# Another order of work in the first stage of a decoder layer, and weights stored in blocks

### Which function is being tuned?

```python
xn = _rmsnorm(h, norm_mix)
proj = xn @ w_in            # q, fg, iv, og, ca, cg: six blocks of 512 columns
forget = lb + (1.0 - lb) * jax.nn.sigmoid(fg)
o, s_new = _hgrn2_scan(heads(silu(q)), heads(1.0 - forget), heads(iv), heads(jnp.log(forget)), s0)
o_a = (_rmsnorm(o, hgrn_out_norm) * silu(heads(og))).reshape(B, T, MIX_A)
u = ca * jax.nn.sigmoid(cg)
z = depthwise_conv31(concat([buf0, u])) + conv_dw_bias
z = layernorm_over_channels(z) * conv_ln_gain + conv_ln_bias
h = h + jnp.concatenate([o_a, silu(z)], axis=-1) @ w_out
xn2 = _rmsnorm(h, norm_ffn)
h = h + (silu(xn2 @ w_ffn_gate) * (xn2 @ w_ffn_up)) @ w_ffn_down
h = h + jax.nn.sigmoid(_rmsnorm(h, norm_ple) @ w_ple_gate) * (p_l @ w_ple_proj)
y = _rmsnorm(h, norm_final)
```

### Which lines change?

- Host and HBM layout: `w_in`, `w_out`, `w_ffn_gate`, `w_ffn_up` and `w_ple_gate` are stored in blocks of 512 columns, and inside a block each partition's 8 rows of 512 values lie in one piece; before, they were 8 rows of the matrix. The bytes moved are the same.
- TensorE: for group 0 the order is `f, q, v, og, cg`, then turns and scores, then `ca`. The convolutions of a group, the turns of its outputs and its layer-norm sums stand among the chunks of `f` and `q` of the group after; the output projection of a group stands in the next group behind `ca` and the updates. For group 3 they stand among the first units of the feed-forward stage.
- The lists of the other engines follow the same order. ScalarE runs the log-and-exponential functions of group 0 ahead of `og` and `cg`, and the reciprocal root of the layer norm with those of the group after. VectorE takes `v` out between the running sums, and subtracts the mean from `z` before it is scaled.
- `u4` holds two channel blocks instead of four; `lnsq` and `lnzb` hold four instead of two; tiles 6 and 7 of `x` have a buffer of their own; group 2 of the normalised tokens for the feed-forward stage no longer goes through HBM.

The lists of ScalarE, VectorE and GpSimd, moved in the same way, are left out here.

```diff
-IN_ORDER = ("f", "q", "og", "cg", "ca", "v")
+IN_ORDER = ("f", "q", "v", "og", "cg", "ca")
...
-    w_in = din("w_in", [D, 3072]); w_out = din("w_out", [D, D])
-    wg = din("wg", [D, DFF]); wu = din("wu", [D, DFF]); wd_d = din("wd", [DFF, D])
-    wpg_d = din("wpg", [D, D]); wpp_d = din("wpp", [256, D])
+    w_in = din("w_in", [6, 524288]); w_out = din("w_out", [2, 524288])
+    wg = din("wg", [6, 524288]); wu = din("wu", [6, 524288]); wd_d = din("wd", [DFF, D])
+    wpg_d = din("wpg", [2, 524288]); wpp_d = din("wpp", [256, D])
...
-    lnsq = at("lnsq", 107520, [128, 2, 512], BF16)
...
-    lnzb = at("lnzb", 109568, [128, 2, 512], BF16)
...
-    u4 = at("u4", HID + 8192, [128, 4, 4, 540], BF16)
+    u4 = at("u4", HID + 8192, [128, 2, 4, 540], BF16)
     cat = at("cat", HID + 16832, [128, 4, 2, 512], BF16)
+    xst_b = at("xst_b", HID + 16832, [128, 2, D], F32)
...
+    lnsq = at("lnsq", HID + 62464, [128, 4, 512], BF16)
+    lnzb = at("lnzb", HID + 66560, [128, 4, 512], BF16)
...
+    def blk(w, b, first, n):
+
+        return w[b, 1024 * first:1024 * (first + n)].rearrange("(p k n) -> p k n", p=128, k=8)
...
     def sync(e):
         def load_x(i):
-            if i >= 5:
+            if i == 5:
+                e.wait_ge(*W("xn1", 3))
+            elif i in (8, 9):
+                e.wait_ge(*W("xn1", i - 4))
+            elif i >= 10:
                 e.wait_ge(*W("xn1", i - 2))
-            e.dma_start(out=xst[:rows(i), i % 2, :], in_=xs if i == 16 else xp[tok(i), :]).then_inc(*Dm("x_in%d" % (i % 2), i))
+            e.dma_start(out=x_home(i), in_=xs if i == 16 else xp[tok(i), :]).then_inc(*Dm(x_landed(i), i))
...
             e.wait_ge(*W("u_out%d" % c, g))
-            if g:
-                e.wait_ge(*W("cv_ps", g - 1, c))
-                if c >= 2:
-                    e.wait_ge(*W("out_ps", 4 * g - 1, 1))
+            if c >= 2:
+                e.wait_ge(*W("cv_ps", g, c - 2))
+            elif g:
+                e.wait_ge(*W("cv_ps", g - 1, c + 2))
             for s in range(4):
-                e.dma_start(out=u4[32 * s:32 * s + 32, c, :, :], in_=uds[c].rearrange("(b p) x -> p b x", p=32)[:, :, s:s + 540]).then_inc(*Dm("u4_in%d" % c, g))
+                e.dma_start(out=u4[32 * s:32 * s + 32, c % 2, :, :], in_=uds[c].rearrange("(b p) x -> p b x", p=32)[:, :, s:s + 540]).then_inc(*Dm("u4_in%d" % c, g))
...
+        e.wait_ge(*W("w_cg"))
+        load_x(4)
+        load_x(5)
         e.wait_ge(*W("w_ca"))
+        load_x(6)
+        load_x(7)
...
             load_u4(g, 1)
             store_u(g, 3)
...
+            if g == 0:
+                load_x(8)
+                load_x(9)
+                load_u4(g, 2)
+                load_u4(g, 3)
+                load_x(10)
+                load_x(11)
+                continue
...
+            if g == 2:
+                load_x2(0, "v")
+                load_x2(1, "og")
...
-        for name in ("og", "cg", "ca", "v"):
+        for name in ("v", "og", "cg", "ca"):
             load_in(name)
-        for j in range(2):
-            e.dma_start(out=wout[:, j, :, :], in_=ksrc(w_out, 512 * j, 512)).then_inc(*Dm("w_out%d" % j))
...
+                    e.dma_start(out=wout[:, j, :, :], in_=blk(w_out, j, 0, 512)).then_inc(*Dm("w_out%d" % j))
+            if g < 3:
+                u_tail(g)
...
-                e.tensor_copy(out=u[:, :, 0:30], in_=u[:, :, 512:542]).then_inc(*N("u_tail", g))
-            for i in range(4 * g, 4 * g + 4):
-                rstd_o(i)
-            layer_norm(g, 2)
+            z_scaled(g, 2)
+            z_scaled(g, 3)
             if g < 2:
-                rstd(0, 4 * g + 8, W("ss0", 4 * g + 8))
...
@@ -741,19 +766,15 @@
                     e.wait_ge(*W("Sb", g, c))
                     ins = e.matmul(bk[:, hs], lhsT=qk[:, h, 0, sl], rhs=ks[:, h, 1, sl], start=False, stop=True)
             ins.then_inc(*N("o_ps", g, c))
-            B.drop(("o", g, c))
 
         def ln_stat(g, c):
-            if c == 0 and g == 0:
-                bank(("ln1", g), "mr", g)
+            if c == 0:
+                bank(("ln1", g), "z_sub", g, 3)
                 bank(("ln2", g), "var", g)
-            elif c == 0:
-                tbank(("ln1", g), "mr", g)
-                tbank(("ln2", g), "var", g)
             e.wait_ge(*W("zb", g, c))
-            e.matmul(ln_sum(g, 1), lhsT=ones_b[:], rhs=lnzb[:, c % 2, :], start=(c == 0), stop=(c == 3))
...
             c0, cn = COLS[col]
-            if k_ == FIRST_COL3:
+            if k_ == FIRST_COL2:
+                e.wait_ge(*W("xn2T", 11))
+            elif k_ == FIRST_COL3:
                 e.wait_ge(*W("xn2T", 15))
             elif k_ == FIRST_COL4:
...
         e.wait_ge(*W("consts_first"))
         for s in range(4):
             transposes(s, "xT", "xnT")
-        for name in IN_ORDER:
+        for name in ("f", "q", "v", "og", "cg"):
             in_block(0, name)
         e.wait_ge(*W("consts_all"))
-        for g in range(NG):
-
+
+        def turns_and_scores(g):
             k_turn(g, 0)
             k_turn(g, 1)
             for h in H4:
                 scores(g, h)
-            if g == 0:
-                conv(g, 0)
-            conv(g, 1)
+
+        def norm_sums(g):
+            for c in range(4):
+                ln_stat(g, c)
+
+        def norm_sums_gone(g):
+            B.drop(("ln1", g))
+            B.drop(("ln2", g))
+
+        def out_gone(g, *cs):
+            for c in cs:
+                B.drop(("o", g, c))
+
+        turns_and_scores(0)
+        in_chunk(0, "ca", 0)
+        in_chunk(0, "ca", 1)
+        for c in range(4):
+            updates(0, c)
+        in_chunk(0, "ca", 2)
+        in_chunk(0, "ca", 3)
+        for i in range(4, 8):
+            transposes(i, "xT", "xnT")
+        for c in range(4):
+            out_tile(0, c)
+        in_chunk(1, "f", 0)
+        in_chunk(1, "f", 1)
+        out_gone(0, 0, 1)
+        conv(0, 0)
+        in_chunk(1, "f", 2)
+        out_gone(0, 2, 3)
+        conv(0, 1)
+        in_chunk(1, "f", 3)
+        in_chunk(1, "q", 0)
+        in_chunk(1, "q", 1)
+        conv(0, 2)
+        for c in range(4):
+            cat_turn(0, c)
+        in_chunk(1, "q", 2)
+        conv(0, 3)
+        in_chunk(1, "q", 3)
+        norm_sums(0)
+
+        for g in range(1, NG):
+
+            i0 = 4 * g - 4
+            in_chunk(g, "v", 0)
+            in_chunk(g, "v", 1)
+            if g < 3:
+                transposes(4 * g + 4, "xT", "xnT")
+                transposes(4 * g + 5, "xT", "xnT")
+            in_chunk(g, "v", 2)
+            norm_sums_gone(g - 1)
+            in_chunk(g, "v", 3)
+            if g == 3:
+                in_sample("v")
+            in_block(g, "og")
+            in_block(g, "cg")
+            if g < 3:
+                transposes(4 * g + 6, "xT", "xnT")
+                transposes(4 * g + 7, "xT", "xnT")
+            if g == 2:
+                transposes(16, "xT", "xnT")
+            in_chunk(g, "ca", 0)
+            in_chunk(g, "ca", 1)
+            turns_and_scores(g)
+            in_chunk(g, "ca", 2)
+            in_chunk(g, "ca", 3)
+            if g == 3:
+                in_sample("ca")
             for c in range(4):
                 updates(g, c)
-            if g == 0:
-                transposes(4, "xT", "xnT")
-                transposes(5, "xT", "xnT")
-            else:
-                transposes(4 * g - 2, "x2T", "x2st")
-                transposes(4 * g - 1, "x2T", "x2st")
+            out_proj(i0)
+            out_proj(i0 + 1)
+            out_proj(i0 + 2)
+            for c in range(4):
+                out_tile(g, c)
+            conv(g, 0)
+            transposes(i0, "x2T", "x2st" if g < 3 else "xn2T")
+            out_proj(i0 + 3)
+            transposes(i0 + 1, "x2T", "x2st" if g < 3 else "xn2T")
+            conv(g, 1)
+            out_gone(g, 0, 1)
+            if g == 3:
+                break
+            in_chunk(g + 1, "f", 0)
+            out_gone(g, 2)
+            in_chunk(g + 1, "f", 1)
+            out_gone(g, 3)
+            transposes(i0 + 2, "x2T", "x2st")
             conv(g, 2)
+            in_chunk(g + 1, "f", 2)
+            in_chunk(g + 1, "f", 3)
+            transposes(i0 + 3, "x2T", "x2st")
             conv(g, 3)
             for c in range(4):
-                B.drop(("U", g, c))
-            for c in range(4):
-                if g == 0 and c >= 2:
-                    transposes(4 + c, "xT", "xnT")
-                out_tile(g, c)
-                ln_stat(g, c)
-            if g == 0:
-                B.drop(("ln1", g))
-                B.drop(("ln2", g))
-            if g == 3:
-                break
-
-            in_block(g + 1, "f")
-            in_block(g + 1, "q")
+                cat_turn(g, c)
+            in_chunk(g + 1, "q", 0)
+            in_chunk(g + 1, "q", 1)
+            norm_sums(g)
+            in_chunk(g + 1, "q", 2)
+            in_chunk(g + 1, "q", 3)
             if g == 2:
                 in_sample("f")
                 in_sample("q")
-            else:
```

(309 more changed lines are left out.)

426 lines of the change are left out of this document (156 added, 270 removed).

### What did one profiled run look like?

The page is one execution under the profiler, slowest core; times in us unless marked ns, Lnnn a source line. Parts: engine busy times, 40 slices in busy tenths (PEclk is TensorE's granted clock), DMA queues, the critical chain, the costliest instruction groups (busy, mean ns, idle before and its releaser), DMA issues.

```text
span 979.0 us, 16577 instructions; the slowest of 8 cores (969.2 to 979.0 us)
## 1 busy us (share of the span) xinstructions
PE 907.8 (93%) x5547; PEld 466.6 (48%) x5547; DVE 450.4 (46%) x665; ACT 379.1 (39%) x630; POOL 182.1 (19%) x302
## 2 busy tenths in 40 slices
PE   4967798899889989998999999999999999999994
PEld 2434344544445444443475464645554444444442
DVE  3084547747572777579621122212113344444444
ACT  2365575486456554412321121111113333333333
POOL 6402301230140023232120000000001122122111
PEclk9987899899899999999899999999999999999999
DMA  9995107413525768854129953050520222222111
GB/s 183 159 198 140 44 7 216 152 55 94 150 87 87 202 194 227 174 145 119 44 40 164 168 85 51 1 86 1 86 93 6 89 92 67 71 92 85 57 56 54
DMA packets 71898, 100.88 MB, mean 103 GB/s; under 512 B 4155, under 2 KB 55035, under 8 KB 71801
## 3 DMA queue, kind: packets, MB, share of 16 engines
q1 hardware_dynamic: 42377, 70.43, 24.0%
q0 software_dynamic: 29440, 29.40, 20.7%
HBM read 101.87 MB, written 28.18 MB: 133 GB/s over the span
## 4 chain that ended last, share of the span: by engine, by line
PE 73%; DVE 9%; issue 5%; DMA 5%; ACT 5%; POOL 1%; SPq 0%; DVEq 0%; ACTq 0%; POOLq 0%
PE pg L808 31%; PE pg L1027 17%; PE pg L667 7%; PE pg L1052 6%; PE pg L665 2%; DMA hst<-xp 2%; PE pg L783 2%; DVE L L1500 2%; DMA uds<-u 2%; PE pg L699 1%; PE pg L1060 1%; ACT junk L1079 1%; ACT xtok L1079 1%; DMA u<-uds 1%; DVE x2st L1453 1%
## 5 line engine op out<-in xcount | busy, mean ns | idle before, releaser
L808 PE MATMUL pg<-xn2T,slot 128*128 128x512 bf16 (+1 forms) x1600 | 291.6, 344 | 0.0
L808 PEld LDWEIGHTS pg<-xn2T,slot 128*128 128x128 bf16 x1600 | 156.2, 98 | 131.2 <-issue 7.4
L1027 PE MATMUL pg<-wdn,hid 128*128 128x512 bf16 (+1 forms) x748 | 166.6, 379 | 0.0
L1695 DVE TENSOR_TENSOR hid<-hid,pg 128x512 bf16<-128x512 bf16 (+1 forms) x110 | 65.2, 593 | 203.9 <-PE pg L808 199.5
L1079 ACT ACTIVATE hid<-pg 128x512 bf16<-128x512 f32 (+1 forms) x110 | 57.3, 522 | 236.3 <-PE pg L808 236.3
L1027 PEld LDWEIGHTS pg<-wdn,hid 128*128 128x128 bf16 (+1 forms) x748 | 73.0, 99 | 84.3 <-issue 0.4
L1052 PE MATMUL pg<-wpgs,xn3T 128*128 128x512 bf16 (+1 forms) x272 | 64.3, 379 | 3.0 <-DVE xn3T L1838 3.0
L667 PE MATMUL pg<-xnT_odd,win 128*128 128x512 bf16 x256 | 59.3, 392 | 4.9 <-DVE lnB L1565 3.3
L1831 DVE TENSOR_TENSOR hd<-hd,pg 128x512 f32<-128x512 f32 (+1 forms) x34 | 23.4, 687 | 83.0 <-PE pg L1027 83.0
L474 POOL TENSOR_SCALAR ss<-ss 128x1 f32<-128x1 f32 (+1 forms) x68 | 14.1, 207 | 251.2 <-ACT junk L1079 197.0
L667 PE MATMUL pg<-xnT_even,win 128*128 128x512 bf16 x256 | 57.9, 387 | 1.5 <-DVE xnT_even L1453 1.5
(11 more groups left out here) (228 smaller groups left out, 1140.9 us busy)
## 6 DMA issues: line engine op xcount, KB each, us to landing
u<-uds SPq DMA_DIRECT2D x64, 135.0 KB, 4.8
hst<-xp SPq DMA_DIRECT2D x16, 512.0 KB, 6.3
h1s<-hst SPq DMA_DIRECT2D x16, 512.0 KB, 4.9
hd<-h1s SPq DMA_DIRECT2D x16, 512.0 KB, 4.1
yp<-yb SPq DMA_DIRECT2D x16, 512.0 KB, 2.9
xst<-xp SPq DMA_DIRECT2D x13, 512.0 KB, 4.8
win<-w_in POOLq DMA_DIRECT2D x5, 1024.0 KB, 24.2
slot<-wg POOLq DMA_DIRECT2D x5, 1024.0 KB, 11.6
```

Of the source, the lines that this page charges most:

```text
L808: ins = e.matmul(bk[:, :cn], lhsT=w[:, k, 128 * n:128 * n + 128], rhs=xn2T[min(col, 3)][:, k, c0 - 512 * min(col, 3):c0 - 512 * min(col, 3 ...
L1027: ins = e.matmul(bk[:r, :], lhsT=hid[:, k, tok(i)], rhs=wd[:, k, 512 * half:512 * half + 512], start=(k == 0), stop=(k == 21))
L1695: e.tensor_tensor(out=h_, in0=h_, in1=B.at(("ff", k_, 1))[:, :cn], op=ALU.mult).then_inc(*N("hid", k_))
```

### What were the times without the change?

| what | value |
|---|---|
| time, median of 3 runs | 979.37 us (978.44 to 980.01) |
| profiled execution, its own time | 980.6 us |
| its span (slowest core, 3) | 979.0 us |
| spans of the 8 cores | 969.2 to 979.0 us |
| TensorE matmul busy | 907.8 us (93%) |
| VectorE, ScalarE, GpSimd busy | 450.4, 379.1, 182.1 us |
| share of the chain that ended last | TensorE 73%, VectorE 9%, issue 5%, DMA 5%, ScalarE 5% |
| bytes moved by DMA | 100.88 MB, 71,898 packets |
| queue of casting DMAs | 29,440 packets, 29.40 MB, 20.7% of the 16 engines |

### Did it help?

Slower: a run takes 3.5% more time than it did.

| kernel | median us | lowest to highest | before on the same chips | ratio (95% interval) |
|---|---|---|---|---|
| changed kernel, 4 runs | 1012.89 | 1012.18 to 1013.78 | 979.65 | 1.0348 (1.0334 to 1.0362) |

What follows compares the result with a forecast made beforehand. TensorE was taken to bound the kernel, not full in the first stage: about 15 us back at 40 to 110 us, about 7 in two later stretches and 2 at group 3's end, 24 us less, 955 us, range 938 to 970 us.

Steps and rivals of the forecast that it cites:

- 26.2 us between 40 and 110 us: First stage, group 0's convolution: 17.8 us idle plus 8.4 us of slow clock on TensorE, about 15 us to come back.
- the two later stretches: 150 to 190 and 230 to 270 us: 9.3 us idle plus 6.4 us of slow clock, about 7 us to come back.
- the three waits for `x2st`: TensorE's waits for VectorE's x2st ahead of the turns, 8.1 us, placed in the stretches 150 to 190 and 230 to 270 us.
- A few microseconds of new waits at og and cg in each group: The new order holds the next chunks to banks ScalarE frees only after its logarithms; a few microseconds in each group.
- The strongest way to the other side: ScalarE's logarithms ahead of og and cg: TensorE waits some 7 us more in four groups, about 983 us; slower 0.06.
- I count nothing: Weights in one piece per partition: fewer, larger reads, but TensorE hardly waits for weights, so no gain or loss counted.
- Group 3's end gives 2 us: Group 3's last convolutions now lie among feed-forward units, which gives 2 us.
- short idle times cost twice: TensorE's idle time plus lower granted clock: 17.8 and 8.4 us at 40 to 110 us, 9.3 and 6.4 us later.

### Why was the prediction wrong?

The forecast was 955 us, 24 us faster; the change measured 33.2 us slower, ratio 1.0348 (1.0334 to 1.0362).

The main cause is the place of two small items in the new order: a store in SyncE's list, and the transposes of the sample tile, which stood too early in the lists of TensorE and VectorE. Moving them gave back 19.8 of the 34.1 us with the large blocks of matmuls left in the new order. The weights in blocks are the next part, 6.6 us, and with that taken back too the new order of the large blocks stood 5.9 us above the kernel before. With the new order alone and the weights as before, the kernel took 1007.64 us (29.7 us slower). The largest single item is a store: SyncE kept half a buffer of normalised tokens behind a load that waited for another store. VectorE, which needed the buffer, idled 12.1 and 11.7 us in two groups, and all behind it in its list came later. With GpSimd's copy moved ahead the kernel took 1010.34 us, and with the store moved ahead as well 997.37 us: 12.8 us for one line. TensorE had waited 5.65 us at the transposes of tile 16, the samples' tokens; placed where their input is ready, they gave 7.0 us more (990.72 us), and the weights as rows again 6.6 us (985.12 us).

Each row of this table was measured on top of those above it, and by the intervals of the ratios each can be off by some 2 us.

| part of the 34.1 us (0.0348 of 979.4) | us | how it was measured |
|---|---|---|
| GpSimd's copy of four columns behind the roots of the x tiles | 1.9, hardly told from none | moved alone |
| SyncE's store behind the load of h | 12.8 | moved as well |
| transposes of the sample tile ahead of ca | 7.0 | moved as well |
| larger pieces of weights | 6.6 | taken back last |
| what is left | 5.9 | the last kernel against before |

In another order the sizes can differ: the layout, taken back first and not last, gave 4.4 us (ratio 1.0303 for 1.0348). The store was never moved without the copy.

Point by point:

- That TensorE idles in group 0 while u goes to HBM and comes back, and that the chunks of f and q can lie over this trip, was right in mechanism: the trip is out of the chain. Its size was off. Of 26.2 us between 40 and 110 us about 15 were to come back, and 4.9 us did (q of group 1 ended at 115.04 instead of 119.93 us; 2.0 us at the median of the eight cores). The forecast had put all 17.8 us of idle time there down to the trip. In the trace of the kernel before, the waits of TensorE from 40 to 110 us give it only 5.0 us, the first line here; the rest of the idle time ended on other engines:

```profile
PE pg L699 <- DMA u<-uds: 5.0, 2, 2.8
PE pt L709 <- DVE qk L1514: 3.8, 2, 3.0
PE pg L667 <- DVE lnB L1565: 3.3, 1, 3.3
```

  In the changed kernel TensorE waited in group 0 for the transposed tokens (`xnT_odd`, 4.7 + 3.4 us up to 115 us) and other parts of VectorE and ScalarE.
- The step that failed is that in the later groups waits would go: "of the 15.7 us in the two later stretches about 7" come back. It took TensorE's list as the thing that decides and let the others follow. In fact groups 1 to 3 took 28.7 us more, since the others' lists had been rearranged too and none of them was walked through. The trace could not show the store's new place, but SyncE's list did: the kernel before stores the first half of the normalised tokens ahead of the last three loads of h of a group, and the changed kernel behind all of them, and these loads wait for stores of h. The reading of the old trace was a little off too: of the three waits for `x2st`, 8.1 us in all, only two (3.7 and 3.2 us) lie in the two stretches.
- "A few microseconds of new waits at og and cg in each group" was right: TensorE waited 14.7 us in four groups for `V`, VectorE's copy of v, and `og`, ScalarE's part (6.7 + 2.7 + 1.2 + 4.1). The strongest way to the other side was built on such waits at 7 us a group. They were not the main cause: with the copy, the store and the sample tile moved they are still there (13.7 us), though the kernel is 21.7 us faster. They can be part of what is left.
- "I count nothing" for the layout was wrong by its size. It cost 3.1 us on the old order (981.12 us) and 6.6 us on the new order with the three moves. TensorE indeed hardly waits for weights; it was another queue's load, the samples' convolution history `hist`, that landed later beside the larger packets, in 14.2 us at the longest with the blocks and in 8.6 us with rows in the same order. TensorE waited 5.2 us for it.
- "Group 3's end gives 2 us" was not seen by itself. Behind 432 us the changed kernel lost some 9 us, and the wait for `hist` is most of it: 5.2 us, and then 16 matmuls in 5.94 instead of 3.63 us, at a granted clock of 0.60 from 452 to 459 us.
- That short idle times cost twice, once as idle time and once at the lower clock, was right. It worked in the other direction: 24.4 us more idle time came with 8.8 us more busy time for the same matmuls.

What stays open is what makes up the last 5.9 us. In the last kernel (three moves, weights as rows) the medians of the eight cores put group 0 at 1.8 us less than before, groups 1 to 3 at 8.0 us more and the rest at 2.1 us more. TensorE's waits for `V` and `og` and VectorE's for the layer norm's `lnA` (22.4 us, 1.8 before) are candidates, and no run took one away. Open is also why the layout by itself costs 3.1 us on the old order, most of it in group 0.

### What carries over to other kernels?

When the list of one engine is reordered, walk each other list for items that are tiny and now stand behind a wait that they don't need: a store that frees a buffer, a copy of four columns, the last odd tile. Such an item costs not its own time but that of all that stands behind its reader. And read a wait as the last of several: ask how much earlier the next one under it would have ended, as taking away the first gives back no more than that: with GpSimd's copy moved, VectorE's waits of 16.9 us for it went, some 13 us of TensorE's had been put down to them, and the kernel gained 1.9 us.

### What did the hardware show that was not expected?

Pieces of 8,192 bytes in place of 1,024 made the casting loads hardly faster. With nothing else changed, `slot<-wg` landed in 11.3 instead of 11.6 us and `win<-w_in` in 23.5 instead of 24.2 us (medians of the slowest cores), for all that the packets fell from 29,440 to 10,624 at the same 29.40 MB. Loads of the other queue beside them landed later: `hist` (240 KB) in 7.7 instead of 5.8 us, `xst` in 6.8 instead of 4.8 us and `hst` in 7.0 instead of 6.3 us (512 KB each). In the new order this holds for `hist` (9.6 for 6.7 us with the three moves) and not for `xst`, which took 7.3 us with blocks and 7.5 us with rows. So in these kernels the size of one queue's pieces had a price for its neighbours, paid where a small load had a deadline.
